# First token tile routed during the last query products of the merge stage, in eighteen pieces on VectorE

## The edit

`front` gains 16 score products on TensorE (one after each of the query products `Q1 + 2` to `Q1 + 17`), two copies on ScalarE, and the routing of tile 0 in 18 parts on VectorE, one or two in an item from `Q1 + 14` to `Q1 + 31`. The keys are loaded there too. Expert numbers and gates of tile 0 are left in two tensors that live across the stages. `peer` loses the loads of queries and keys for tile 0, `scores(0)`, its copies and its routing; it loads `x1` of tile 0 first, loads the keys later, and GpSimd gathers without a wait for routing. Some semaphores of the second stage are taken from the pool that is not cleared between stages.

```diff
--- before.py
+++ after.py
@@ front
-        qo, = over(("f_qo", [P, 4, NX1]))
+        qo, sk, s1, tv, ti, tf, bv, bi, ba, bf, ex, ef, iota = over(
+            ("f_qo", [P, 4, NX1]), ("f_sk", [P, 2 * PH, NK]), ("f_s1", [P, 2 * PH, NK]), ("f_tv", [P, 2 * PH, TOPK]),
...
+        ROUTE_AT = {14: (0,), 16: (1,), 17: (2,), 18: (3,), 19: (4,), 20: (5,), 21: (6,), 22: (7,), 23: (8,), 24: (9,), 25: (10,),
+                    26: (11,), 27: (12,), 28: (13, 14), 29: (15,), 30: (16,), 31: (17,)}
...
+                    if i == Q1 + RW - 1:
+                        sp.dma_start(sk[:, :, :], io["keysT"]).then_inc(sk_in, 16)
+                        sp.dma_start(iota[:, :], io["iota16"]).then_inc(sk_in, 16)
...
+                def scores(m):
+                    pe.wait_ge(q_out, m + 1)
+                    if m == 0:
+                        pe.wait_ge(sk_in, 32)
+                    if m == 8:
+                        pe.wait_ge(s_copied, 1)
+                    nc.tensor.matmul(acc[:, 4 + m // 4 % 2, m % 4 * NK:(m % 4 + 1) * NK], qo[:, m % 4, 0:P], sk[:, m, :],
+                                     start=True, stop=True).then_inc(scored, 1)
...
                         query(i)
+                        if 2 <= i - Q1 < NTL + 2:
+                            scores(i - Q1 - 2)
...
+                        act.wait_ge(scored, min(m - 3, NTL))
...
+                def copy_scores(half):
+                    act.wait_ge(scored, 8 * half + 8)
+                    nc.scalar.copy(s1[:, 8 * half:8 * half + 8, :].rearrange("p a b -> p (a b)"),
+                                   acc[:, 4:6, :].rearrange("p a n -> p (a n)")).then_inc(s_copied, 1)
...
+                    if i in (Q1 + 10, Q1 + 18):
+                        copy_scores((i - Q1 - 10) // 8)
...
+                def route(part):
...
+                    if part in (0, 3):
+                        half = part // 3
+                        dve.wait_ge(s_copied, half + 1)
+                        best8(narrow, 8 * half, 8 * half + 8, tv, 0)
+                        where8(narrow, 8 * half, 8 * half + 8, tv, ti, 0)
+                    if part in (1, 4):
+                        half = part // 4
+                        strike8(narrow, 8 * half, 8 * half + 8, tv)
+                        best8(narrow, 8 * half, 8 * half + 8, tv, 8)
+                    if part in (2, 5):
+                        half = part // 5
+                        where8(narrow, 8 * half, 8 * half + 8, tv, ti, 8)
...
+                    if part in (14, 17):
+                        v.tensor_reduce(ex[:, part // 17, :], eq.rearrange("p h k a -> p (h k) a"), AX, ALU.add)
+                        dve.drain()
+                    if part == 17:
+                        v.scalar_tensor_tensor(ef[:, :], ex[:, 0, :], float(NK), ex[:, 1, :], ALU.mult, ALU.add)
+                        dve.drain()
+                        v.tensor_copy(ei0[:, :], ef[:, :])
+                        dve.drain()
...
+                    for part in ROUTE_AT.get(i - Q1, ()):
+                        route(part)
@@ peer
-                for half in range(2):
-                    ks = slice(8 * half, 8 * half + 8)
-                    sp.dma_start(qt[:, ks, :], dr["qT"][ks, :, 0:P].rearrange("k p n -> p k n")).then_inc(q_first[half], 16)
-                    sp.dma_start(sk[:, ks, :], io["keysT"][:, ks, :]).then_inc(q_first[half], 16)
+                sp.dma_start(x1[:, 0, :], dr["x1"][0:P, :]).then_inc(x1_in[0], 16)
...
-                sp.dma_start(x1[:, 0, :], dr["x1"][0:P, :]).then_inc(x1_in[0], 16)
+                sp.dma_start(sk[:, :, :], io["keysT"]).then_inc(sk_in, 16)
...
-                scores(0)
...
-                copy_scores(0)
...
-                for part in range(6):
-                    route(0, part)
...
                 tl.clear_last(pool)
-                pool.wait_ge(routed, 1)
                 for k in range(PICKS):
-                    gather(k, io["expert_u"], ei[:, 0, k:k + 1])
+                    gather(k, io["expert_u"], ei0[:, k:k + 1])
```

More of the change, by code:

```diff
@@ L821, in mamba_and_samples @@
         v_new_in = tl.sem("e_v_new_in")
-        lf_in = tl.sem("e_lf_in")
-        k_in = [tl.sem(f"e_k_in{s}") for s in range(RK)]
-        v_in = [tl.sem(f"e_v_in{s}") for s in range(RV)]
+        lf_in = tl.pool_sem("e_lf_in")
+        k_in = [tl.pool_sem(f"e_k_in{s}") for s in range(RK)]
+        v_in = [tl.pool_sem(f"e_v_in{s}") for s in range(RV)]
         q_out = tl.sem("e_q_out")
@@ L1364, in _, with front @@
                         new_scores(g + 1)
-def front(nc, tl, io, dr):
+def front(nc, tl, io, dr, ei0, gt0):
     NTL = D // P
@@ L1387, in front @@
         xa, = over(("f_xa", [P, KA, T]))
-        qo, = over(("f_qo", [P, 4, NX1]))
+        qo, sk, s1, tv, ti, tf, bv, bi, ba, bf, ex, ef, iota = over(
+            ("f_qo", [P, 4, NX1]), ("f_sk", [P, 2 * PH, NK]), ("f_s1", [P, 2 * PH, NK]), ("f_tv", [P, 2 * PH, TOPK]),
+            ("f_ti", [P, 2 * PH, TOPK], U32), ("f_tf", [P, 2 * PH, TOPK]), ("f_bv", [P, PH, TOPK]), ("f_bi", [P, PH, TOPK], U32),
+            ("f_ba", [P, PH, TOPK], U32), ("f_bf", [P, PH, TOPK]), ("f_ex", [P, 2, PICKS]), ("f_ef", [P, PICKS]), ("f_iota", [P, TOPK]))
         mixH, = over(("f_mixH", [P, KT, T], F32R))
@@ L1442, in front @@
         q_out = tl.sem("f_q_out")
+        sk_in = tl.sem("f_sk_in")
+        scored = tl.sem("f_scored")
+        s_copied = tl.sem("f_s_copied")
         q_stored = [tl.pool_sem(f"f_q_stored{k}") for k in range(4)]
@@ L1798, in x1_lo, with best8, where8, strike8 @@
                                     ALU.subtract).then_inc(x1_split, 1)
+                def route(part):
+                    four = [P, PH, TOPK, TOPK]
+                    eq = s1[:, :, :].rearrange("p (h k) (a b) -> p h (k a) b", k=2, b=TOPK)
+                    narrow = lambda i: s1[:, i, :]
+                    wide = lambda i: s1[:, 2 * i:2 * i + 2, :].rearrange("p a b -> p (a b)")
+                    def best8(src, lo, hi, vals, at):
+                        for i in range(lo, hi):
+                            v.max(vals[:, i, at:at + 8], src(i))
+                        dve.drain()
+                    def where8(src, lo, hi, vals, idx, at):
+                        for i in range(lo, hi):
+                            v.max_index(idx[:, i, at:at + 8], vals[:, i, at:at + 8], src(i))
+                        dve.drain()
+                    def strike8(src, lo, hi, vals):
+                        for i in range(lo, hi):
+                            v.match_replace(src(i), vals[:, i, 0:8], src(i), LOW)
+                        dve.drain()
[11 more added lines that the diff above has]
+                        where8(narrow, 8 * half, 8 * half + 8, tv, ti, 8)
+                    if part == 5:
+                        v.tensor_copy(tf[:, :, :], ti[:, :, :])
+                    if part == 6:
+                        halved = tv[:, :, :].rearrange("p (h k) a -> p h k a", k=2)
+                        v.tensor_tensor(eq, halved[:, :, 0, :].unsqueeze(3).to_broadcast(four),
+                                        halved[:, :, 1, :].unsqueeze(2).to_broadcast(four), ALU.add)
+                        dve.drain()
+                    if part == 7:
+                        best8(wide, 0, 4, bv, 0)
+                        where8(wide, 0, 4, bv, bi, 0)
+                    if part == 8:
+                        strike8(wide, 0, 4, bv)
+                        best8(wide, 0, 4, bv, 8)
+                    if part == 9:
+                        where8(wide, 0, 4, bv, bi, 8)
+                        best8(wide, 4, 8, bv, 0)
+                    if part == 10:
+                        where8(wide, 4, 8, bv, bi, 0)
+                        strike8(wide, 4, 8, bv)
+                    if part == 11:
+                        best8(wide, 4, 8, bv, 8)
+                        where8(wide, 4, 8, bv, bi, 8)
+                        v.tensor_tensor(gt0[:, :].rearrange("p (h k) -> p h k", h=PH), bv[:, :, :],
+                                        bv[:, :, 0:1].to_broadcast([P, PH, TOPK]), ALU.subtract)
+                    if part in (12, 15):
+                        if part == 12:
+                            v.tensor_scalar(ba[:, :, :], bi[:, :, :], 4, None, ALU.logical_shift_right)
+                        else:
+                            v.tensor_scalar(ba[:, :, :], bi[:, :, :], 15, None, ALU.bitwise_and)
+                        dve.drain()
+                        v.tensor_copy(bf[:, :, :], ba[:, :, :])
+                        dve.drain()
+                        v.tensor_tensor(eq, iota[:, :].unsqueeze(1).unsqueeze(1).to_broadcast(four),
+                                        bf[:, :, :].unsqueeze(3).to_broadcast(four), ALU.is_equal)
+                        dve.drain()
+                    if part in (13, 16):
+                        side = part // 16
+                        tfh = tf[:, :, :].rearrange("p (h k) a -> p h k a", k=2)[:, :, side, :]
```

(42 more changed lines are left out.)

## The program it belongs to

```python
def block(xb):                                          # a tile of tokens
    q = (xb @ w_query).reshape(tn, PEER_HEADS, 2, PK_HALF)
    s = jnp.einsum('thkd,hknd->thkn', q, sub_keys)      # 8 heads x 2 halves x 128 keys
    top_s, top_i = lax.top_k(s, 16)
    cand_s = (top_s[:, :, 0, :, None] + top_s[:, :, 1, None, :]).reshape(tn, 8, 256)
    cand_i = (top_i[:, :, 0, :, None] * 128 + top_i[:, :, 1, None, :]).reshape(tn, 8, 256)
    best_s, best_j = lax.top_k(cand_s, 16)
    experts = jnp.take_along_axis(cand_i, best_j, axis=-1)
    gates = jax.nn.softmax(best_s, axis=-1)
    act = gelu(jnp.einsum('thkd,td->thk', expert_u[experts], xb))
    return jnp.einsum('thk,thkd->td', gates * act, expert_v[experts])
```

## Where the time went without the edit

| what | us |
|---|---|
| median of 3 runs (lowest, highest) | 5273.61 (5265.58, 5284.23) |
| the profiled execution: its own time | 5260.49 |
| the profiled execution: its span | 5258.6 |
| busy in the span: TensorE, VectorE, GpSimd, ScalarE | 3984.0, 3327.4, 1476.5, 933.3 |
| last store of a query product issued by GpSimd (start) | 2809.87 |
| first gather of an expert row issued (start) | 2882.70 |
| store of one dense step to `Ha`, median from issue to landing | 9.2 |

### Its profile

One profiled execution on the slowest core, in us unless ns is written; L12 is line 12 of the kernel. 1 busy time (PEld: TensorE's weight loads), 2 busy tenths in 40 slices (PEclk: granted clock), 3 DMA queues, 4 the chain that ended last, 5 costly groups with the idle time before them and its releaser, 6 DMA issues. The chain is left out here.

```text
span 5258.6 us, 61057 instructions
## 1 busy us (share of the span) xinstructions
PE 3984.0 (76%) x24165; PEld 3204.5 (61%) x24165; DVE 3327.4 (63%) x4454; ACT 933.3 (18%) x1274; POOL 1476.5 (28%) x1641
## 2 busy tenths in 40 slices
PE   8999999999968887999998999999999700000000
PEld 7999999999955666997896555555555400000000
DVE  2323333343336666334445977879788799999998
ACT  2222232232222233223341000000000000000000
POOL 0000000000044441000010222222222377777774
PEclk9999999999978888999999999999999855555555
DMA  4332332333269996326566999999999999999998
GB/s 158 115 129 96 104 111 96 109 101 104 80 235 353 346 356 248 110 102 219 165 222 222 418 421 418 396 418 421 421 420 421 394 403 410 409 410 410 409 410 330
DMA packets 339992, 1462.12 MB, mean 278 GB/s; under 512 B 87268, under 2 KB 116356, under 8 KB 199928
## 3 DMA queue, kind: packets, MB, share of 16 engines
q0 software_dynamic: 175328, 995.65, 46.9%
q1 hardware_dynamic: 133608, 430.42, 22.9%
q10 hardware_dynamic: 30768, 32.11, 1.8%
HBM read 1362.71 MB, written 94.75 MB: 277 GB/s over the span
## 5 line engine op out<-in xcount | busy, mean ns | idle before, releaser
L2242 DVE SCALAR_TENSOR_TENSOR i_acc<-i_row,i_cf,i_acc 128x2048 f32<-128x2048 f32 x571 | 1344.8, 2355 | 156.7 <-DMA i_row<-in_expert_v,i_ei 120.4
L2049 PE MATMUL i_p_h<-i_xT,i_ut 128*128 128x384 f32 x4096 | 1322.0, 486 | 0.0
L2049 PEld LDWEIGHTS i_p_h<-i_xT,i_ut 128*128 128x128 f32 x4096 | 778.8, 190 | 540.8 <-DMA i_xT<-tmp_x1T 0.3
L2358 POOL DMA_INDIRECT i_row<-in_expert_v,i_ei x576 | 545.9, 948 | 635.5 <-DVE i_acc L2242 511.2
L265 PE MATMUL a_acc<-a_xh,a_wh 128*128 128x288 f32 x3104 | 672.4, 298 | 18.5 <-DVE a_xl L491 13.4
L265 PE MATMUL a_acc<-a_xh,a_wl 128*128 128x288 f32 x3104 | 665.6, 296 | 0.0
L265 PE MATMUL a_acc<-a_xl,a_wh 128*128 128x288 f32 x3104 | 665.0, 296 | 0.0
L265 PEld LDWEIGHTS a_acc<-a_xh,a_wh 128*128 128x128 f32 x3104 | 499.7, 189 | 30.0 <-issue 27.8
L2233 DVE CUSTOM_DVE_ANT_0 i_row<-i_row,i_acc 128x2048 f32<-128x2048 f32 x192 | 433.7, 2286 | 126.0 <-DMA i_row<-in_expert_u,i_ei 124.1
L265 PEld LDWEIGHTS a_acc<-a_xl,a_wh 128*128 128x128 f32 x3104 | 500.8, 189 | 0.0
L265 PEld LDWEIGHTS a_acc<-a_xh,a_wl 128*128 128x128 f32 x3104 | 500.8, 189 | 0.0
(11 more groups left out here) (314 smaller groups left out, 5337.8 us busy)
## 6 DMA issues: line engine op xcount, KB each, us to landing
i_ut<-in_u_tiles SPq DMA_DIRECT2D x128, 1024.0 KB, 9.6
a_w<-in_w_in SPq DMA_DIRECT2D x97, 1024.0 KB, 4.9
f_w<-in_w_out SPq DMA_DIRECT2D x32, 1024.0 KB, 5.1
f_w<-in_w_query SPq DMA_DIRECT2D x32, 1024.0 KB, 5.2
tmp_Ha<-i_ho ACTq DMA_DIRECT2D x128, 192.0 KB, 9.2
tmp_uT<-a_out POOLq DMA_DIRECT2D x65, 288.0 KB, 2.4
f_w<-in_w_bs SPq DMA_DIRECT2D x16, 1024.0 KB, 4.8
tmp_xcT<-f_cv POOLq DMA_DIRECT2D x32, 288.0 KB, 4.3
```

Of the source, the lines that this page charges most:

```text
L2049: last = nc.tensor.matmul(p_h[:, e % 2, 0:ND], ut[:, e % RU, k * P:(k + 1) * P], xT[:, k, :], start=(k == 0), stop=(k == KT - 1))
L2242: v.scalar_tensor_tensor(acc, row[:, m % R, :], cf[:, j, k:k + 1], acc, ALU.mult, ALU.add).then_inc(row_used, 1)
L2358: pool.indirect_dma_start(row[:, m % R, :], None, table, bass.IndirectOffsetOnAxis(index, axis=0)).then_inc(row_in[m % R], 16)
```

## Expected

The prediction took the dense work, with TensorE busy throughout, to set the first pick. The dense start hardly moves and its last store lands slightly sooner, in sum about 5 us saved: 5268 us, range 5250 to 5282.

## Timing with the edit

Slower: a run takes 0.66% more time than it did.

| | before | after |
|---|---|---|
| median of 7 runs (lowest, highest) | 5273.61 (5259.35, 5284.23) | 5306.32 (5300.22, 5318.43) |
| profiled execution: time, span | 5260.49, 5258.6 | 5306.32, 5304.6 |

The change made the kernel slower: the ratio after to before is 1.0066, 95% interval 1.0051 to 1.0082, some 33 us by the medians.

What follows compares the result with a forecast made beforehand.

Steps and rivals of the forecast that it cites:

- The gathers' wait of 72.3 us goes: GpSimd's idle 72.3 us before its first gather, behind scores and routing of tile 0, is taken out; gathers begin some 60 us earlier.
- The gather stream gains only about 25 us, as the DMA engines are full: Gathers ahead of the picks: 72 us at 269 GB/s are 47 us at 412, so the stream gains about 25 us.
- The first pick waits for the dense work, so an earlier gather stream is worth little: At the first pick, gathers and dense work end together; gathers ending 25 us earlier only wait for the last dense store.
- The dense work begins within 5 us of before: Start of TensorE's dense work: moves under 5 us, despite a later stage and first weights competing with eight gathers.
- Strongest way to the other side: Early gathers hold back the dense work's first weights and inputs by 10 us or more: about 5284 us; slower, chance 0.10.
- The other rival: The dense stream was slowed by its rivals and catches up, so the 25 us count: about 5249 us; faster, chance 0.22.
- The scores cost 7.5 us in the merge stage: TensorE, full in the query products, takes the 16 scores on top, so the next stage begins about 7.5 us later.
- The last store lands a few us sooner: At the end of the dense work, the last store lands a few us sooner with no gathers beside it.

## Review

### Why the prediction was wrong

Forecast were 5268 us, 5250 to 5282, most likely no change; measured were 5306.32, slower by 33 us. The main cause: the dense expert products set the first pick, and with the routing done early the first expert gathers ran beside the loads that the dense work begins with. While both DMA queues had work, the loads got 18% of the bytes. TensorE paused 19.1 us for its token inputs, ran its first products at a mean granted clock of 0.65 (2849 to 2890 us; its two levels are 1.2 and 2.4 GHz), and took 1370.3 us for the dense work instead of 1341.8. With the gathers held back until the opening loads had landed, all else as changed, the kernel took 5272.93 us, 0.9998 of before.

Point by point:

- **The gathers' wait of 72.3 us goes.** Right: the first gather came 9.9 us after the last store of the merge stage, not 72.8.
- **The gather stream gains only about 25 us, as the DMA engines are full.** Wrong, it gained nothing: from the last store of the merge stage to the last gather ahead of the picks there were 1373.8 us before and 1394.6 after. The size itself was sound: with the gathers held until the token inputs had landed, and tile 4 routed later so that VectorE no longer waited for it, the stream ended 22 us sooner (1351.6 us). Overlooked was the order on VectorE: after eight rows it routes tile 4, whose scores come after eight dense steps, and there it stood for 95.0 us. The gathers are tied to the dense work by this wait, and where the dense work is late, so are they.
- **The first pick waits for the dense work, so an earlier gather stream is worth little.** Right, and the reason why nothing was won. The pick waited 8.24 us for the last dense store, and 52.89 us in the kernel where tile 4 was routed later.
- **The dense work begins within 5 us of before.** Missed by little, and wrong in substance: counted from the first product of the merge stage it began 6.1 us later, 4.0 of them in that stage. But a start isn't a run. Its first step needs four quarters of the inputs, and three of them were still to come. This is the step that failed, and with it the premise that the dense work hardly moves: the eight gathers beside these loads were seen, but priced as a shift of the start, not as pauses of the first step (19.1 us) and what follows from them (9.4 us). Before the change the loads had the DMA engines to themselves in this stretch, 72 us at 269 GB/s; after it they moved 1400 packets of 1.6 KB beside 1397 of 7.3 KB of the gathers (2850 to 2880 us).
- **"Strongest way to the other side": the gathers hold back the dense work by 10 us or more, about 5284 us.** The right mechanism at a third of its size: 28.5 us. 19.1 us are pauses; 6.9 us are the 24 products between them, 0.55 to 0.68 us each against 0.32, at a mean granted clock of 0.65; the last 2.5 us came in the 232 products right behind. It was given a chance of 0.10, which was far too little, as the rows before showed the dense work without slack (TensorE busy 666.13 of 670 us).
- **The other rival: the dense work catches up, and the 25 us count.** Wrong: behind its first eight steps it took 1253.65 us before and after.
- **The scores cost 7.5 us in the merge stage.** Too much: that stage grew by 4.0 us in all. **The last store lands a few us sooner.** Not shown: around the end of the dense work such a store took 7.0 us from issue to landing before and 7.1 after (medians, 4100 to 4190 and 4150 to 4235 us). The 1.8 us less from the last dense product to the first pick don't show it, since before the change the pick followed the last gather.

That VectorE's wait wasn't the cause was shown by routing tile 4 after 48 rows in place of 8: its wait fell to 58.1 us, and the kernel took 5348.47 us, 42 more than the changed one by the medians, because the gathers that went on took the DMA engines from the dense weights, for which TensorE then paused 31.7 us. Holding the gathers only until the inputs had landed gave 5284.94 us, with a pause of 12.18 us for weights left. Argued, not shown apart: how much of the delay is due to sharing and how much to the order in the loads' queue. With the inputs put ahead of 1 MB of other rows the kernel took 5286.17 us, with 13.0 us of pauses left.

### What to carry to other kernels

When two streams end together, freeing one wins nothing until the other moves; ask first what the freed one will take from it. Work that becomes ready at the start of a stage meets the loads with which the stage opens, so hold it back until the bound engine has its inputs and its first buffers. Where two queues share the DMA engines, compare the sizes of their packets: here the queue with the small ones got the small share. And look at the first wait behind the one you remove: here a scheduled point on VectorE took back the whole head start.

### What the runs showed of the hardware that was not expected

TensorE paid for its pauses twice: three waits of 5.7 to 7.1 us came with products at about half speed between them (0.55 to 0.68 us, 0.32 else, at a mean granted clock of 0.65), so that 19.1 us of waiting became 28.5.

Two busy DMA queues came out equal in packets, not in bytes or time: from 2850 to 2880 us the gathers moved 1397 packets and all loads of SyncE 1400, but 10.15 MB against 2.19. So the loads, which the bound engine needed, had 19.6% of the DMA engines' time.
